# Sparse attention of the sample group opened at the second tile of the memory attention, and its ticks in the prompt's attention dealt out by transfers

**Trace summary.** How to read it: one execution, slowest core, us unless ns; L and a number is a source line. 1 busy time by engine, 2 the same in 40 slices (tenths; PEclk the granted TensorE clock), 3 DMA queues, 4 the chain that set the end, 5 groups by cost and what they waited for, 6 DMA issues and landing times. The chain is left out here.

```text
span 2312.2 us, 36855 instructions
## 1 busy us (share of the span) xinstructions
PE 2107.2 (91%) x14543; PEld 1951.5 (84%) x14560; DVE 1555.2 (67%) x2089; ACT 665.8 (29%) x1150; POOL 966.9 (42%) x701
## 2 busy tenths in 40 slices
PE   5969999999999996657778899999999999999997
PEld 4938887889989995545455799998999999999997
DVE  6069999999969996946775445557666665554313
ACT  4153222222223213402333312343222222222102
POOL 5113432222112212777775223446766776522120
PEclk9999999999999997866899999999999999999999
DMA  5112223233223245887775545512222212353212
GB/s 178 42 53 54 63 63 82 83 117 118 93 67 133 85 133 208 285 313 251 247 227 149 160 129 150 180 72 75 63 79 84 84 58 83 133 189 107 70 37 101
DMA packets 240361, 283.15 MB, mean 122 GB/s; under 512 B 38243, under 2 KB 193936, under 8 KB 237629
## 3 DMA queue, kind: packets, MB, share of 16 engines
q1 hardware_dynamic: 192462, 158.12, 22.3%
q0 software_dynamic: 23552, 70.28, 9.6%
q10 hardware_dynamic: 24183, 52.52, 6.0%
HBM read 229.08 MB, written 52.15 MB: 122 GB/s over the span
## 5 line engine op out<-in xcount | busy, mean ns | idle before, releaser
L3046 PE MATMUL banks<-ffn_in_hi,ffn_in_w_hi 128*128 128x272 f32 x1232 | 357.9, 291 | 10.0 <-DVE ffn_b L3315 4.1
L3049 PE MATMUL banks<-ffn_in_hi,ffn_in_w_lo 128*128 128x272 f32 x1232 | 357.1, 290 | 0.0
L399 PE MATMUL banks<-h_hi,in_w_hi 128*128 128x384 f32 (+1 forms) x1056 | 351.1, 333 | 0.8 <-ACT pidx_relu_out L1867 0.8
L401 PE MATMUL banks<-h_hi,in_w_lo 128*128 128x384 f32 (+1 forms) x1056 | 344.6, 326 | 0.0
L400 PE MATMUL banks<-h_lo,in_w_hi 128*128 128x384 f32 (+1 forms) x1056 | 344.2, 326 | 0.0
L421 POOL TENSOR_TENSOR in_w_lo<-in_w_raw,in_w_hi 128x1024 fp32r<-128x1024 f32 x48 | 128.0, 2668 | 380.2 <-ACT in_w_hi L205 380.1
L421 POOL TENSOR_TENSOR ffn_w_lo<-ffn_w_raw,ffn_w_hi 128x512 fp32r<-128x512 f32 (+2 forms) x64 | 114.8, 1794 | 366.7 <-ACT ffn_w_hi L205 366.7
L3046 PEld LDWEIGHTS banks<-ffn_in_hi,ffn_in_w_hi 128*128 128x128 f32 x1232 | 234.0, 190 | 11.4 <-issue 11.4
L3049 PEld LDWEIGHTS banks<-ffn_in_hi,ffn_in_w_lo 128*128 128x128 f32 x1232 | 233.9, 190 | 0.0
L399 PEld LDWEIGHTS banks<-h_hi,in_w_hi 128*128 128x128 f32 x1056 | 198.5, 188 | 11.5 <-issue 9.9
L3048 PE MATMUL banks<-ffn_in_rest,ffn_in_w_hi 128*128 128x272 f32 x704 | 204.3, 290 | 0.0
(11 more groups left out here) (440 smaller groups left out, 4870.7 us busy)
## 6 DMA issues: line engine op xcount, KB each, us to landing
in_w_raw<-in_w_in SPq DMA_DIRECT2D x48, 512.0 KB, 3.8
ffn_in_w_raw<-in_w_ffn_in SPq DMA_DIRECT2D x44, 512.0 KB, 4.8
merge_gate<-gate_spill_dram SPq DMA_DIRECT2D x24, 544.0 KB, 3.8
f_spill_dram<-ffn_f SPq DMA_DIRECT2D x22, 544.0 KB, 3.4
ffn_f_raw<-f_spill_dram SPq DMA_DIRECT2D x22, 544.0 KB, 5.3
ffn_w_raw<-in_w_ffn_out SPq DMA_DIRECT2D x24, 384.0 KB, 3.6
gate_spill_dram<-second_out ACTq DMA_DIRECT2D x16, 544.0 KB, 2.7
room<-q_spill_dram ACTq DMA_DIRECT2D x8, 1024.0 KB, 7.2
```

The costliest lines, as they stand in the source:

```text
L399: nc.tensor.matmul(out, self.w_hi[:, s, k, :], g.hi[:, k, a:a + w], start=(k == 0), stop=False)
L401: mm = nc.tensor.matmul(out, self.w_lo[:, s, k, :], g.hi[:, k, a:a + w], start=False, stop=(k == g.kc - 1))
L3046: nc.tensor.matmul(out, w_hi, b_hi[i][:, k, cols], start=(k == 0 and i not in GOES_ON), stop=False, skip_group_check=True)
L3049: mm = nc.tensor.matmul(out, w_lo, b_hi[i][:, k, cols], start=False, stop=(k == KH - 1), skip_group_check=True)
```

**Starting point.**

| | before |
|---|---|
| time, median of 3 runs | 2314.73 us (2309.51 to 2316.34) |
| the profiled execution: time, span | 2313.79 us, 2312.2 us |
| mean granted TensorE clock | 0.955 |
| PE, DVE, ACT, POOL busy, share of the span | 91%, 67%, 29%, 42% |
| last pass of the selection ends, first key transfer is issued | 887.97 us, 894.41 us |
| first tick on VectorE (L882) | 919.41 us |
| last value transfer is issued (L718) | 1282.0 us |
| issues of indirect transfers, keys and values | 128 and 128 |

**Task.**

```python
def dsa_sample(q, k_new, v_new, qi, ki_new, wi, cache_k, cache_v, cache_idx_k, page_table):
    n, t = q.shape[:2]
    past = page_table.shape[1] * PAGE_SIZE
    n_sel = min(TOPK_MAX, (past + t) // 4)          # 256
    ki_past = cache_idx_k[page_table].reshape(n, past, IDX_DIM)
    ki_all = jnp.concatenate([ki_past, ki_new], axis=1)
    qpos = past + jnp.arange(t)
    idx, valid = select_keys(indexer_scores(qi, wi, ki_all), qpos, n_sel)
    in_past = (idx < past)[..., None, None]
    pidx = jnp.minimum(idx, past - 1)
    phys = _gather_rows(page_table, pidx // PAGE_SIZE)
    off = pidx % PAGE_SIZE
    nidx = jnp.clip(idx - past, 0, t - 1)
    kg = jnp.where(in_past, cache_k[phys, off], _gather_rows(k_new, nidx))
    vg = jnp.where(in_past, cache_v[phys, off], _gather_rows(v_new, nidx))
    return sparse_attend(q, kg, vg, valid)          # 8 heads of 64, softmax over the 256 rows

def mem_attend(q, mk, mv):
    s = jnp.einsum('nthd,nmhd->nhtm', q, mk).astype(jnp.float32) * (MEM_HEAD_DIM ** -0.5)
    p = jax.nn.softmax(s, axis=-1).astype(mv.dtype)
    return jnp.einsum('nhtm,nmhd->nthd', p, mv)
```

**Modification.**

- The 64 queries are turned, copied and stored to DRAM at the end of `second_products` instead of by the memory attention's first instructions; the loads that spread the first eight are issued by SP first thing in the memory attention. For that the queries are read back after selection pass 6 of 8 instead of after the list is made: the last two passes write to another place (`late`), and the transposes of the list come after those of the memory keys and values.
- The first tick stands in step 1 of the memory attention instead of step 3. Steps 0 to 7 have 0, 1, 2, 3, 3, 2, 2, 2 ticks instead of 0, 0, 0, 3, 3, 3, 3, 3; both make 15, and the ten later steps keep 2 each. In steps 1 and 2 VectorE does the tick after the tile's own copy.
- The operands of the gather's matmuls are zeroed in step 3 and filled in step 4 (both in step 0 before); the padding of the sample group's memory queries moves from step 2 to step 5.
- In the prompt's attention the 46 ticks are dealt out so that a tick weighs 1, plus 2 for each pair of transfers that GpSimd issues in it, instead of all alike. Counted from the two rules, the first four blocks get about 10 ticks instead of 14, and the last block about 10 or 11 instead of 9, among them most of the last value transfers.

```diff
--- before.py
+++ after.py
@@ -726,12 +724,6 @@
             if k < 16 * NPAIR:
                 self.pool_keys(pool, k)

-    def pe_first(self, pe):
-        nc, m = self.nc, self.m
-        for j in range(4):
-            mm = nc.tensor.transpose(m.B[7][0:NS, j * P:(j + 1) * P], m.qT[:, j, SEQ:NT], m.ident[:, :])
-        mm.then_inc(self.q_turned, 1)
-
     def pe_tick(self, pe, n):
         nc, m = self.nc, self.m
         i, at = n // 16 - 1, n % 16
@@ -780,19 +771,14 @@
                                       start=False, stop=(q == 15 and f == 1), skip_group_check=True)
         mm.then_inc(self.v_used, 1)

-    def act_first(self, act):
-        nc, m = self.nc, self.m
-        act.wait_ge(self.q_turned, 1)
-        nc.scalar.copy(self.qtok, m.B[7][0:NS, :]).then_inc(self.q_evac, 1)
-        act.wait_ge(self.q_evac, 1)
-        act.dma_start(m.q_spill[:, :], self.qtok).then_inc(self.q_out, 16)
-        act.wait_ge(self.q_out, 16)
+    def sync_first(self, sp):
+        sp.wait_ge(self.m.own_queries_stored, 16)
         for g in range(2):
-            self.load_queries(act, g)
-
-    def load_queries(self, act, g):
+            self.load_queries(sp, g)
+
+    def load_queries(self, eng, g):
         rows = self.m.q_spill[4 * g:4 * g + 4, :].rearrange("(a t) d -> a t d", a=1)
-        act.dma_start(self.spread[g % 2], rows.to_broadcast([P, 4, DA])).then_inc(self.q_in[g % 2], 16)
+        eng.dma_start(self.spread[g % 2], rows.to_broadcast([P, 4, DA])).then_inc(self.q_in[g % 2], 16)

     def act_tick(self, act, n):
         nc, m = self.nc, self.m
@@ -810,11 +796,14 @@
             act.wait_ge(self.v_used, 16 * (i + 1))
             nc.scalar.copy(self.outn[:, :], m.B[7][:, 3 * P:4 * P]).then_inc(self.copied, 1)

-    def dve_first(self, dve):
-        nc, m = self.nc, self.m
+    def dve_zero(self, dve):
+        nc = self.nc
         nc.vector.memset(self.spreadb[:, :], 0.0).then_inc(self.prepared, 1)
         nc.vector.memset(self.q_bd[:, :, :, :], 0.0).then_inc(self.prepared, 1)
         nc.vector.memset(self.pT[:, :, :, :], 0.0).then_inc(self.prepared, 1)
+
+    def dve_first(self, dve):
+        nc, m = self.nc, self.m
         dve.wait_ge(self.prepared, 3)
         for odd in range(2):
             o = odd * HD
@@ -896,17 +885,26 @@
                                             ).then_inc(self.padded, 1)

 
+def value_uses(n):
+
+    return [v for v in range(16 * NPAIR) if 16 * (v // 16) + 20 + v % 16 * 11 // 16 == n]
+
+
 def gather_ticks():

     ticks, done = [], 0
     for i in range(QB + NSEQ + 2):
-        n = 0 if i < 3 else 3 if i < QB else 2
+        n = i if i < 3 else 3 if i < 5 else 2
         ticks.append(list(range(done, done + n)))
         done += n
+    weight = [b + 2 for b in range(QB) for _ in range(HEADS // 2)] + [2, 2, 2]
+    cost = [1 + 2 * (len(value_uses(t + 3)) + (t + 3 < 16 * NPAIR)) for t in range(done, Gather.TICKS)]
     start = done
-    weight = [b + 2 for b in range(QB) for _ in range(HEADS // 2)] + [2, 2, 2]
     for n in range(len(weight)):
-        upto = start + (Gather.TICKS - start) * sum(weight[:n + 1]) // sum(weight)
+        share = sum(cost) * sum(weight[:n + 1])
+        upto = done
+        while upto < Gather.TICKS and sum(cost[:upto + 1 - start]) * sum(weight) <= share:
+            upto += 1
         ticks.append(list(range(done, upto)))
         done = upto
     return ticks
@@ -957,6 +955,7 @@
                 sp.dma_start(values[s % 4], m.cache_mem_v[s].rearrange("(t p) n -> p t n", p=P)
                              ).then_inc(cv_in[s % 4], 16)

+            gather.sync_first(sp)
             for s in range(2):
                 keys(s)
             for s in range(2):
@@ -1132,18 +1131,20 @@
                     sample_negmax((i - 12) // 4)
                 if QB - 1 <= i < QB + NSEQ - 1:
                     half_keys(i - QB + 1)
-                if i == 0:
-                    gather.dve_first(dve)
-                for k in ticks[i][:1]:
+                for k in before:
                     gather.dve_tick(dve, k)
                 if 1 <= i <= QB:
                     half_turned(i - 1)
-                if i == 2:
+                if i == 5:
                     pad_queries()
                 if i in (12, 16):
                     sample_normalise((i - 12) // 4)
-                for k in ticks[i][1:]:
+                for k in ticks[i][len(before):]:
                     gather.dve_tick(dve, k)
+                if i == 3:
+                    gather.dve_zero(dve)
+                elif i == 4:
+                    gather.dve_first(dve)

         def scalar(act):
             def weigh(i):
@@ -1961,7 +1961,10 @@
         tied = m.room[:, R_C + SW // 2:R_C + SW].bitcast(BF16)
         rowcode = m.room[:, R_C + 2 * NT:R_C + 2 * NT + HALF].bitcast(I32)
         lists = [m.room[:, R_B + i * HALF:R_B + (i + 1) * HALF] for i in range(2)]
+        late = nc.alloc_sbuf_tensor_at("sel_late_lists", [P, 2, HALF], F32, offset=m.lo_at)
+        LATE = 6
         moving = m.room[:, R_D:R_D + HALF].bitcast(I32)
+        own = m.room[0:NS, R_D:R_D + DA]
         pagesf = ctx.enter_context(nc.sbuf_tensor("sel_pages", [P, NPAGE // 2], F32))
         page_of = ctx.enter_context(nc.sbuf_tensor("sel_page_of", [P, NPAGE // 2], I32))
         within = ctx.enter_context(nc.sbuf_tensor("sel_within", [P, PAGE], F32))
@@ -2010,7 +2014,7 @@
                 sp.dma_start(slabs[c % NSLAB], wcols(m.w_mem_kv, c * P, P)).then_inc(kv_w_in[c % NSLAB], 16)
             sp.wait_ge(s_coded, 1)
             sp.dma_start(m.omT[:, :, :], m.queries_spill[:, 0:MH, :]).then_inc(q_back, 16)
-            sp.wait_ge(s_listed, 1)
+            sp.wait_ge(s_moved, 1)
             sp.dma_start(m.qT[:, :, :], m.queries_spill[:, MH:, :]).then_inc(q_back, 16)
             sp.wait_ge(kv_t_ev, 4)
             sp.dma_start(m.o_mk.rearrange("(t p) n -> p t n", p=P), mkv[:, :, 0:512]).then_inc(m.mkv_stored, 16)
@@ -2084,11 +2088,8 @@
                                           slabs[c % NSLAB][:, k, :], memT[:, k, :, :],
                                           start=(k == 0), stop=(k == KD - 1))
                 mm.then_inc(kv_full, 1)
-            pe.wait_ge(s_listed, 1)
-            pe.wait_ge(gemm.emptied[0], 3 * gemm.first[-1] + 3)
-            for f in range(2):
-                mm = nc.tensor.transpose(m.B[0][:, f * P:(f + 1) * P], fin[:, f * P:(f + 1) * P], m.ident[:, :])
-            mm.then_inc(s_rows, 1)
+            for s in range(2):
+                pe.wait_ge(gemm.emptied[s], 3 * gemm.first[-1] + 3)
             pe.wait_ge(kv_ev, KD)
             for n in range(4):
                 if n >= 2:
@@ -2098,11 +2099,19 @@
                                              mkvT[:, 4 * (n % 2) + k, (n // 2) * P:(n // 2 + 1) * P], m.ident[:, :])
                 mm.then_inc(kv_t, 1)
                 if n == 1:
-                    pe.wait_ge(s_copied, 1)
-                    for f in range(2):
-                        mm = nc.tensor.matmul(m.B[1][:, f * NS:(f + 1) * NS], m.mirror[:, :],
-                                              turned_rows[:, (1 - f) * P + NS:(2 - f) * P], start=True, stop=True)
-                    mm.then_inc(s_mirror, 1)
+                    pe.wait_ge(q_back, 32)
+                    for j in range(4):
+                        mm = nc.tensor.transpose(m.B[3][0:NS, j * P:(j + 1) * P], m.qT[:, j, SEQ:NT], m.ident[:, :])
+                    mm.then_inc(own_turned, 1)
+            pe.wait_ge(s_listed, 1)
+            for f in range(2):
+                mm = nc.tensor.transpose(m.B[4][:, f * P:(f + 1) * P], fin[:, f * P:(f + 1) * P], m.ident[:, :])
+            mm.then_inc(s_rows, 1)
+            pe.wait_ge(s_copied, 1)
+            for f in range(2):
+                mm = nc.tensor.matmul(m.B[5][:, f * NS:(f + 1) * NS], m.mirror[:, :],
+                                      turned_rows[:, (1 - f) * P + NS:(2 - f) * P], start=True, stop=True)
+            mm.then_inc(s_mirror, 1)

         def scalar(act):
             def evac_gates(r, s, r0):
@@ -2192,6 +2201,12 @@
                 act.wait_ge(kv_t, n + 1)
                 nc.scalar.copy(mkv[:, n // 2, (n % 2) * 512:(n % 2) * 512 + 512], m.B[6 + n % 2][:, :]
                                ).then_inc(kv_t_ev, 1)
+                if n == 1:
+                    act.wait_ge(s_moved, 2)
+                    act.wait_ge(own_turned, 1)
+                    nc.scalar.copy(own, m.B[3][0:NS, :]).then_inc(own_copied, 1)
+                    act.wait_ge(own_copied, 1)
+                    act.dma_start(m.q_spill[:, :], own).then_inc(m.own_queries_stored, 16)
             for s in range(2):
                 act.wait_ge(gate_out[s], 16 * (NR + 1))
                 act.wait_ge(gemm.emptied[s], 3 * gemm.first[-1] + 3)
@@ -2306,10 +2321,17 @@
             now, nxt = nxt, now
             for k in range(8):
                 step = 1 << k
+                if k == LATE:
+                    for s in range(2):
```

(24 more changed lines are left out.)

**Forecast.** GpSimd's row transfers were taken to bind the kernel from the sparse attention's opening to about 1200 us. From 2314.7 us, 11 us (opening 8, hand-over 3) and 10 us (prompt) came off: 2294 us, 8 in 10 between 2281 and 2308.

**Outcome.** About level: a run takes 0.47% less time than it did.

The kernel after took 2302.16 us (median of 5 runs, 2298.46 to 2305.09), the kernel before 2315.55 us beside it (median of 5, 2309.51 to 2319.17). The ratio is 0.9953 (95% interval 0.9939 to 0.9968): 0.47% of 2315.55 is 11 us, 7 to 14 by the interval. Forecast were 2294 us, 2281 to 2308.

What follows compares the result with a forecast made beforehand.

Steps and rivals of the forecast that it cites:

- The hand-over gives some 3 us: Before the memory attention: the queries' last reload issued about two selection passes sooner, store and reload partly before the stage; some 3 us.
- GpSimd sets the pace from the opening on, so a shift is kept: Sample group's sparse attention, opening to about 1200 us: GpSimd's 256 row transfers (320 us) bind, so the 11 us shift stays.
- The sooner first tick saves 8 of the pause's 15 us: Opening of the sample group's sparse attention: GpSimd's 15.17 us standstill after ten issues mostly closes; 8 us counted, VectorE being nearly as loaded.
- The new deal takes 10 us of waits away: Prompt's attention: fewer ticks in short blocks cut VectorE's key-row waits (17.6 us) and TensorE's value-row waits (10.4 us); 10 us counted.
- The strongest way to the other side is the tail of the last block: Prompt's last block: trailing value transfers, mixes and placing exposed by 20 us, opening giving only 5, short blocks nothing: 2330 us.

**Why the time came out at 2302 us and not at 2294 us.**

The main cause of the gain is the hand-over between the products' stage and the memory attention. With the queries read back, turned and stored sooner and the list turned last, and nothing else of the change, the kernel took 2307.5 us where the kernel before took 2313.1 us on the same chip, and the whole change 2303.9 us. From the selection's first compacting pass to the first key transfer it is 65.6 us in the profile before and 60.9 or 61.0 us in all eight profiles of kernels that have it. About 3.5 us of the 4.7 come from the gap between the pass that writes the row numbers and the first transfer (6.7 us before, 3.1 after), the other 1.2 us from the list's own turn. The next stage had waited for the reload of the queries, which landed 7.5 us after its issue, at 891.6 us, and began 2.1 us later; now it begins 2.1 us behind the row numbers. The remainder of the measured 9 to 11 us is the new deal of the prompt's ticks, and the sooner first tick brought nothing that can be measured.

- "The hand-over gives some 3 us": right in kind, too small by 1.7 us of the trace. The direct reading was at hand: the next stage began 9.6 us after the reload of the queries was issued at 884.08 us, and the change issues the reload 10 us sooner, counted from the selection's first compacting pass, so whatever comes last after it sets the gain. The forecast named only the queries' way. By an estimate from the rows before, the reload alone is worth 1 us of the gap: the stores of the new memory keys and values were issued until 890.5 us, because TensorE turned the list ahead of them, and turning the list last is what takes that away.
- "GpSimd sets the pace from the opening on, so a shift is kept": not so in the opening (next point), borne out behind it. From 965 to 1065 us the kernel after has GpSimd wait only once for another engine, for 1.4 us, and 0.30 us before each issue otherwise. With the large zeroing moved out of the opening as well, the prompt's attention began 5.5 us sooner after the first transfer, and the kernel took 2296.4 us.
- "The sooner first tick saves 8 of the pause's 15 us": this step failed. It brought nothing that can be measured, where some 3 us either way would be lost in the scatter: 2306.4 us with it and 2307.5 us without it, at the same ratio of 0.9975 to the kernel before. The pause was an idle time of GpSimd, and it lay in front of a stretch in which VectorE is full in either order (39.1 of 40 us busy before, 37.5 after), while GpSimd with the pause closed held only 19.5 of the 30.4 us that it can hold. VectorE has the same ticks, maxima, copies and zeroing to do before step 8 in either order. GpSimd was 14 us ahead after ten transfers and level after forty, and its waits for VectorE in the opening added up to no less (20.5 to 24.4 us in five profiles with the sooner tick, 20.3 to 21.2 us in three without). The forecast had said that VectorE's work "isn't less, only moved" and still credited half of the pause. The size of VectorE's work is what counts: with the zeroing of 3.47 us moved to a step where VectorE has idle time, the fortieth transfer came 3.7 to 6.8 us sooner.
- The Trainium skill ("VectorE: DVE Perf Modes", section "Zero memsets can be issued as uint32 (trn2)") states that a memset takes one cycle per element whatever the type; by the page's clock of 0.96 GHz that is an estimate of 4.27 us for 4096 elements. The trace agrees if the idle time ahead of the row is counted: the row has 3.47 us and stands behind 0.80 us in which VectorE waited for nothing, 4.27 us in all.
- "The new deal takes 10 us of waits away": mis-sized, it brought 2.5 to 4 us. The waits that it was counted on did shrink (VectorE's for key rows from 17.6 to 6.9 us, TensorE's for value rows from 10.4 to 6.4 us), and in the first 150 us of the prompt's attention TensorE was busy for 130.5 instead of 115.7 us. But the ticks and their transfers went to the last 84 us, where TensorE then was busy for 59.0 instead of 67.9 us. The one new wait that stands out there, 7.7 us behind a step of four ticks, isn't by itself the loss: cut to three ticks a step it fell to 1.7 us, the wait for another of VectorE's copies rose by 4.9 us, and the kernel took 2301.8 us. The granted clock is part of it: 0.86 and 0.89 in the two windows of these 84 us instead of 1.00 and 0.97, and some 3 us by the estimate from TensorE's rows at the lower level. But the hand-over and the sooner tick under the old deal lose as much there (some 4 us by the same estimate), so it doesn't set the new deal apart. What exactly limits that last stretch stays open; it isn't one wait.
- "The strongest way to the other side is the tail of the last block": the tail is there, 3.7 us from the prompt's last scaling to the last placing instead of 0.6 us. It gave nothing back, on balance: with three trailing ticks instead of six, and two steps of five ticks in front of the end, the kernel took 2312.1 us, 8 us more, and TensorE's waits for value rows from 1200 to 1300 us rose from 3.8 to 13.3 us. Left at the end, those ticks cost less than packed in front of it.

That GpSimd was the engine that mattered behind the opening, to about 1200 us, was read rightly: it holds 39.0 of the 50 us from 1115 us in the kernel after. Its 256 issues need more than the 320 us counted, though, since 38 of them took over 1.2 us, 26.4 us above 0.95 us in all before and 23.2 us after. The Trainium skill ("Perfetto Trace Analysis", section "DMA Instruction — SWDGE (GPSIMD)") says that such a row ends when the descriptors are made and not when the data has moved. The trace agrees: a row has 0.95 us, and in the kernel before the data land 4.2 us (keys) and 3.7 us (values) after their issue in the median.

**What to carry to other kernels.**

A pause of one engine at the start of a stretch is worth nothing if another engine is full for the rest of it: add up the work of the engine that the pause waits for, up to the point where the stretch changes its limit, and credit only what is taken out of that sum. Look at the gap between the last result of a stage and the first instruction of the next, and list what lands or ends in it, latest first: here a load that could be issued sooner came last, and stores that waited behind the list 1 us ahead of it, so both had to go. That gap was the surest gain here. When work is dealt out again between steps, compare windows from the stage's start to its end, since what the first windows win the last may give back.

**What the runs showed of the hardware that wasn't expected.**

- An issue of GpSimd isn't always 0.95 us: in the profiles before and after 38 of the 256 took over 1.2 us, up to 2.15 us. A wait in front doesn't explain them: of the 17 and 18 issues with more than 0.4 us of idle time in front only 5 and 3 are among them, and the other 33 and 35 stand 0.30 us behind the issue before. What makes them long, no run shows.
- Parts of the program that no kernel changed scattered from profile to profile: the first 825 to 830 us by 5.4 us and the last 1003 to 1008 us by 4.8 us. A stretch between two instructions close to the change (65.6 against 60.9 us) told what the totals of single profiles couldn't.
